# Attention scores in blocks of two pairs of key tiles, and a first FFN block taken chunk by chunk

## The edit

Five parts. The scores of two consecutive pairs are issued together, the masks of the diagonal behind both, and the first score matmul waits for all four score banks; their stream has priority 0 instead of 2. The half-masked key tile of a diagonal pair is stored compactly, so that one exponential of 768 columns stands for two of 512 and 256. The two query halves leave their output banks by a copy each, and the first one's copy comes before the second half is complete. In the first block of both FFNs, the four products of a token tile go to four banks, row chunk by row chunk, each chunk as soon as its part of hT is there. At the start the casts of the first weights are all on GpSimd, the squares of the first norm on ScalarE and VectorE alone, and the first output weights are loaded after the second input block; the scheduler's model of the DMA starts at 4.5 us.

```diff
-        self.t_dma = 0.0
+        self.t_dma = 4.5
...
-                if b % 2 == 0:
-                    W.add((tag, "b", b // 2), wb[b // 2][:, 0:(4096 if b else 2048)], 4096 if b else 2048)
+                if b == 1:
+                    W.add((tag, "b", 0), wb[0][:, 0:2048], 2048)
+                elif b and b % 2 == 0:
+                    W.add((tag, "b", b // 2), wb[b // 2], 4096)
...
-                e = ("act", "dve", "pool", "act", "pool", "act", "dve", "pool")[k]
+                e = (("act", "dve") * 4 if done[0] == "f1" else ("act", "dve", "pool", "act", "pool", "act", "dve", "pool"))[k]
...
+                flags.add((*done, k))
...
+        f_all = pool_of(0, 1, 2, 3, 4, 5, 6)
...
                     if b == 0:
-                        yield flag((tag, "h", t))
-                    us, keys = held.setdefault(((b + 1) // 2, t), ([], []))
+                        bks = []
+                        for j in range(2):
...
+                            for half in range(2):
+                                yield f_all.free
+                                bks.append(f_all.get())
+                        for k in range(KC):
+                            yield flag((tag, "h", t, k))
+                            if tag == "f1":
+                                yield flag(("w0", k))
+                            for i in range(4):
+                                c = k * 512 + (i % 2) * 256 + (i // 2) * 128
+                                yield mm(bk(bks[i]), wt[:, c:c + 128], hs(t, k), k == 0, k == KC - 1, [wbk[k], hTb[t][k]],
+                                         [bkb[bks[i]]], TT)
...
-            for n, (h, qt, p) in enumerate(pairs):
-                pp, w = h % 2, n % 2
...
+            for n0 in range(0, len(pairs), 2):
+                two = [(n, *pairs[n]) for n in (n0, n0 + 1)]
...
+                            first = n == n0 and kk == 0 and m == 0
+                            ops.append(mm(o, dk[pp][pr, kt * 128:(kt + 1) * 128], dq[pp][pr, qt * 256 + q0:qt * 256 + 256],
+                                          kk == 0, True, [dkb[pp][kt // 4], dqb[pp][qt // 2]],
+                                          bkb[0:4] if first else [bkb[2 * w + m]], (256 - q0) // 2,
+                                          sig=(kk == 1 and not diag), group=False, rows=64))
...
+                for op in ops:
+                    yield op
+                for n, h, qt, p in two:
+                    w, e = n % 2, n % 3
+                    yield lambda: pv_done[0] >= n - 2
...
+                    if p < qt:
+                        yield act(ET[e][:, :], pw[w][:, :], AF.Exp, rd, [ETb[e]], 1024, scale=0.125)
+                    else:
+                        yield act(e3[:, :, 0:384], s3[:, :, 0:384], AF.Exp, rd, [ETb[e]], 768, scale=0.125)
...
-            yield cp(r4[:, half * 2:half * 2 + 2, :], p4[:, :, 0:258], [bkb[4], bkb[5]], [rawb[half]], 516)
-            o_free[0] = h * 8 + qt + 1
+            yield cp(r4[:, half * 2 + q, :], bk(4 + q)[:, 0:258], [bkb[4 + q]], [rawb[half * 2 + q]], 258)
+            o_free[q] = h * 8 + qt + 1
...
-            sch.spawn(d_score(), 2)
+            sch.spawn(d_score(), 0)
...
-                    sch.spawn(w_cast("act", (0, 2, 4, 6)), 2)
-                    sch.spawn(w_cast("pool", (1, 3, 5, 7)), 2)
+                    sch.spawn(w_cast(), 2)
```

More of the change, by code:

```diff
@@ L357, in pump, with there @@
             self.P.emit(self.load())
+    def there(self, tag):
+        k = self.where.get(tag)
+        return k is not None and (self.bufs[k].claimed or tag == self.plan[0])
     def take(self, tag):
@@ L566, in build_program @@
             for i in range(2):
-                t_, b_ = L.one(f"dU{i}", 4 * 258, F32, 2)
+                t_, b_ = L.one(f"dU{i}", 4 * 258, F32, 4)
                 dU.append(t_)
@@ L699, in norm @@
                           [xb(k), nrsb[j], b_const], [hTb[t][k]], TT)
+                flags.add((*done, k))
             nrs_s.put(j)
             flags.add(done)
-        f_in, f_out = pool_of(0, 1, 2, 3), pool_of(4, 5, 6)
+        f_in, f_out, f_all = pool_of(0, 1, 2, 3), pool_of(4, 5, 6), pool_of(0, 1, 2, 3, 4, 5, 6)
         sgf_s, uu_s = Slots(range(3)), Slots(range(20))
@@ L724, in outp @@
             def outp(pb, t, us, keys):
+                yield lambda: W.there((tag, "b", pb))
                 wt, wb = W.take((tag, "b", pb))
@@ L760, in ffn @@
             for b in range(11):
+                yield lambda: W.there((tag, "a", b))
                 wt, wb = W.take((tag, "a", b))
@@ L764, in ffn @@
                 for t in range(NT):
+                    us, keys = held.setdefault(((b + 1) // 2, t), ([], []))
                     if b == 0:
-                        yield flag((tag, "h", t))
-                    us, keys = held.setdefault(((b + 1) // 2, t), ([], []))
+                        bks = []
+                        for j in range(2):
+                            yield uu_s.free
+                            us.append(uu_s.get())
+                            keys.append((tag, "u", b, t, j))
+                            for half in range(2):
[9 more added lines that the diff above has]
+                                         [bkb[bks[i]]], TT)
+                        for j in range(2):
+                            sch.spawn(evac(bks[2 * j], bks[2 * j + 1], us[j], keys[j]), 0)
+                        pend.append(outp(0, t, us, keys))
+                        continue
                     for j in range(2):
@@ L1347, in build_program @@
         pairs = [(h, qt, p) for h in range(8) for qt in range(8) for p in range(qt + 1)]
-        s_done, pv_done, o_free = [0], [0], [0]
+        s_done, pv_done, o_free = [0], [0], [0, 0]
         def d_score():
@@ new lines, in d_score @@
+            for n0 in range(0, len(pairs), 2):
+                two = [(n, *pairs[n]) for n in (n0, n0 + 1)]
+                for n, h, qt, p in two:
+                    if p == 0:
+                        yield lambda: all(("dqk", h, t, c) in flags for t in range(qt // 2 + 1) for c in range(2))
+                ops = []
+                for n, h, qt, p in two:
+                    pp, w, diag = h % 2, n % 2, p == qt
+                    for kk in range(2):
+                        kt = 2 * p + kk
+                        q0 = 128 if (diag and kk == 1) else 0
+                        for m in range(2):
+                            pr = slice(m * 64, (m + 1) * 64)
+                            o = pw[w][:, m * 512 + kk * 256:m * 512 + kk * 256 + 256 - q0]
+                            first = n == n0 and kk == 0 and m == 0
[3 more added lines that the diff above has]
+                                          sig=(kk == 1 and not diag), group=False, rows=64))
+                for n, h, qt, p in two:
+                    w = n % 2
+                    for kk in range(2 if p == qt else 0):
+                        for m in range(2):
+                            c0 = m * 512 + kk * 256
+                            ops.append(mm(pw[w][:, c0:c0 + 128], identb, tri, False, True, [b_cbf], [bkb[2 * w + m]], 128,
+                                          sig=(kk == 1), group=False))
+                for op in ops:
+                    yield op
+                for n, h, qt, p in two:
+                    w, e = n % 2, n % 3
+                    yield lambda: pv_done[0] >= n - 2
+                    s3 = pw[w][:, :].rearrange("p (m c) -> p m c", m=2)
+                    e3 = ET[e][:, :].rearrange("p (m c) -> p m c", m=2)
+                    rd = [bkb[2 * w], bkb[2 * w + 1]]
+                    if p < qt:
+                        yield act(ET[e][:, :], pw[w][:, :], AF.Exp, rd, [ETb[e]], 1024, scale=0.125)
+                    else:
+                        yield act(e3[:, :, 0:384], s3[:, :, 0:384], AF.Exp, rd, [ETb[e]], 768, scale=0.125)
+                    s_done[0] = n + 1
@@ L1389, in d_out @@
                 if p == 0:
-                    yield lambda: o_free[0] >= h * 8 + qt
                     g, hl = h // 4, h % 4
@@ L1393, in d_out @@
                 yield lambda: s_done[0] > n
-                e3 = ET[w][:, :].rearrange("p (m c q) -> p m c q", m=2, c=2)
                 diag = p == qt
+                if diag and qt % 2 == 0:
+                    yield dO_s.free
+                    tile = dO_s.get()
                 for kk in range(2):
@@ L1401, in d_out @@
                             continue
+                        if kt == 0:
+                            yield lambda: o_free[q] >= h * 8 + qt
                         for m in range(2):
@@ L1404, in d_out, with d_tail @@
                             last = diag and kk == q
-                            yield mm(bk(4 + q)[:, m * 129:(m + 1) * 129], e3[:, m, kk, q * 128:(q + 1) * 128],
+                            c0 = m * 512 + kk * 256 + (0 if diag and kk == 1 else q * 128)
+                            yield mm(bk(4 + q)[:, m * 129:(m + 1) * 129], ET[w][:, c0:c0 + 128],
```

(24 more changed lines are left out.)

## The program it belongs to

```python
D_MODEL, SEQ, DIFF_HEADS, DIFF_D, D_FF = 1024, 2048, 8, 64, 2816

def swiglu_ffn(h, w_in, w_out):
    gate, up = jnp.split(h @ w_in, 2, axis=-1)
    return (jax.nn.silu(gate) * up) @ w_out

def diff_attention(q, k, v, lam):
    ...
        s = jnp.einsum('bhcqd,bhckd->bhcqk', qblk, kh).astype(jnp.float32) * scale
        qpos = start + jnp.arange(Q_BLOCK)
        s = jnp.where(kpos[None, :] <= qpos[:, None], s, NEG)
        p = jax.nn.softmax(s, axis=-1)
        a = p[:, :, 0] - lam * p[:, :, 1]                                 # (B,H,QB,S)
        return jnp.einsum('bhqk,bhke->bhqe', a.astype(vh.dtype), vh)

def reference(x, mem, positions, ...):
        x = x + FFN_RES * swiglu_ffn(rms_norm(x, g_ffn1[l]), w_ffn1_in[l], w_ffn1_out[l])
        h = rms_norm(x, g_mix[l])
        rq, rk, rv, rg, dq, dk, dv, mq, gates = jnp.split(h @ w_in[l], offsets, axis=-1)
        ...
        y = (gt[:, :, 0] * (ret @ w_br_ret[l])
             + gt[:, :, 1] * (dif @ w_br_diff[l])
             + gt[:, :, 2] * (mo @ w_br_mem[l]))
        x = x + y @ w_o[l]
        x = x + FFN_RES * swiglu_ffn(rms_norm(x, g_ffn2[l]), w_ffn2_in[l], w_ffn2_out[l])
```

## Baseline

| | |
|---|---|
| median of 3 runs | 2467.73 us (lowest 2467.56) |
| profiled execution | 2463.74 us |
| span of its slowest core | 2462.5 us |
| granted TensorE clock, mean of the cores | 0.994 to 0.995 |
| PE, DVE, ACT busy | 2376.0, 1265.3, 979.5 us (96, 51, 40%) |
| chain that ended last | PE 91%, DVE 4%, ACT 3%, issue 1%, DMA 1% |

### One profiled run, no edit

One profiled execution on the slowest core, in us unless ns is written; L12 is line 12 of the kernel. 1 busy time (PEld: TensorE's weight loads), 2 busy tenths in 40 slices (PEclk: granted clock), 3 DMA queues, 4 the chain that ended last, 5 costly groups with the idle time before them and its releaser, 6 DMA issues.

```text
span 2462.5 us, 34634 instructions; the slowest of 8 cores (2459.7 to 2462.5 us)
## 1 busy us (share of the span) xinstructions
PE 2376.0 (96%) x13559; PEld 1140.9 (46%) x13824; DVE 1265.3 (51%) x2403; ACT 979.5 (40%) x1717; POOL 152.3 (6%) x181
## 2 busy tenths in 40 slices
PE   5999999999999999999999999899999999999998
PEld 2444444444444444454444455455554444444443
DVE  5486334486566563113444666566664573343344
ACT  4211110246666664134721576688872121101110
POOL 3000000110000000000000111111100110000000
PEclk9999999999999999999999999999999999999999
DMA  8221221340220203232112100110024312111203
GB/s 229 47 44 25 52 41 33 99 103 18 35 46 7 52 1 69 49 72 52 24 19 54 26 2 1 20 34 2 2 36 103 95 35 52 37 34 33 52 18 137
DMA packets 17292, 116.16 MB, mean 47 GB/s; under 512 B 2160, under 2 KB 2416, under 8 KB 5872
## 3 DMA queue, kind: packets, MB, share of 16 engines
q0 software_dynamic: 10512, 75.50, 17.1%
q1 hardware_dynamic: 6624, 38.44, 4.4%
HBM read 172.66 MB, written 16.78 MB: 77 GB/s over the span
## 4 chain that ended last, share of the span: by engine, by line
PE 91%; DVE 4%; ACT 3%; issue 1%; DMA 1%; SPq 0%; POOL 0%; DVEq 0%; POOLq 0%; ACTq 0%
PE pw L593 90%; ACT ET L604 1%; PE pw L597 1%; DMA xT<-x 1%; DVE hT L608 0%; ACT nrs L604 0%; DVE dU L608 0%; DVE qraw L627 0%; DVE dn L608 0%; ACT sgt L604 0%; DVE dU L627 0%; ACT L604 0%; DVE rets L608 0%; ACT stbf L604 0%; ACT nsq L604 0%
## 5 line engine op out<-in xcount | busy, mean ns | idle before, releaser
L593 PE MATMUL pw<-hT,wbuf 128*128 128x512 bf16 x4720 | 1147.2, 380 | 24.5 <-DVE hT L608 5.8
L593 PEld LDWEIGHTS pw<-hT,wbuf 128*128 128x128 bf16 x4864 | 468.8, 98 | 579.3 <-issue 56.2
L604 ACT ACTIVATE sgf<-pw 128x512 f32<-128x512 f32 x176 | 105.0, 597 | 716.0 <-PE pw L593 690.0
L593 PE MATMUL pw<-uu,wbuf 128*128 128x512 bf16 x1386 | 334.3, 380 | 1.5 <-DVE uu L616 0.2
L604 ACT ACTIVATE ET<-pw 128x1024 bf16<-128x1024 f32 (+2 forms) x352 | 284.9, 830 | 70.9 <-PE pw L593 66.7
L593 PE MATMUL pw<-wbuf,hT 128*128 128x512 bf16 x1233 | 306.5, 379 | 1.9 <-issue 0.3
L616 DVE TENSOR_TENSOR uu<-pw,sgf 128x512 bf16<-128x512 f32 x176 | 121.7, 692 | 291.7 <-PE pw L593 271.9
L593 PEld LDWEIGHTS pw<-uu,wbuf 128*128 128x128 bf16 x1408 | 138.0, 98 | 166.9 <-issue 2.3
L593 PEld LDWEIGHTS pw<-wbuf,hT 128*128 128x128 bf16 x1280 | 121.0, 98 | 131.7 <-issue 5.9
L593 PE MATMUL pw<-Vd,ET 128*128 128x129 bf16 x2176 | 168.6, 220 | 6.2 <-ACT ET L604 3.1
L608 DVE SCALAR_TENSOR_TENSOR xT<-pw,xT 128x512 f32<-128x512 f32 x192 | 131.2, 690 | 76.6 <-PE pw L593 73.1
(11 more groups left out here) (129 smaller groups left out, 2244.7 us busy)
## 6 DMA issues: line engine op xcount, KB each, us to landing
wbuf<-w_in POOLq DMA_DIRECT2D x26, 1024.0 KB, 10.3
wbuf<-w_ffn_in POOLq DMA_DIRECT2D x21, 1024.0 KB, 9.3
wbuf<-w_ffn_out POOLq DMA_DIRECT2D x10, 1024.0 KB, 9.6
xs<-xT SPq DMA_DIRECT2D x4, 2048.0 KB, 13.5
xT<-x SPq DMA_DIRECT2D x6, 1024.0 KB, 23.4
wbuf<-w_br_ret POOLq DMA_DIRECT2D x4, 1024.0 KB, 9.4
wbuf<-w_mem_kv POOLq DMA_DIRECT2D x4, 1024.0 KB, 11.4
x2l<-xs SPq DMA_DIRECT2D x2, 2048.0 KB, 14.3
```

The lines of the kernel that those rows point to most:

```text
L593: return Op("pe", lambda e: e.matmul(out, lhsT=lhsT, rhs=rhs, start=start, stop=stop, **kw), reads, writes, n / 2400.0 + 0.003, 0.17, sign ...
L604: return Op("act", lambda e: e.activation(out=out, in_=in_, func=func, **kw), reads, writes, c, 0.08, fuse=("accum_out" not in kw), tab=TA ...
```

## On the chip

Run time went down by 1.4%.

| | before | after |
|---|---|---|
| median | 2467.67 us | 2432.3 us (2431.69 to 2433.13, 4 runs) |
| ratio | | 0.9857, 95% interval 0.9838 to 0.9876 |
| span of core 2 in the profiled execution | 2462.5 us | 2429.4 us |
| first score matmul starts | 1379.2 us | 1370.7 us |
| x is loaded back, behind the attention | 1871.7 us | 1835.0 us |

The account below looks back on a forecast made before the run. TensorE was taken to bound the attention stage. Fewer turns, waits given back and the start summed as -30 + 8 - 8 = -30 us, giving 2438 us, range 2418 to 2458.

Parts of the forecast that it names:

- The main cause: Attention, TensorE: blocks of two pairs mean fewer changes between 64 and 128 rows, removing about 30 us.
- The price of a turn: Attention, TensorE: about 0.10 us into 64 rows and 0.11 us back, 0.21 us per round trip.
- The number of turns: Attention: one round trip for each of 288 pairs before, 144 with blocks of two.
- The new wait: Attention: a block's first score waits for both exponentials of the block before; 8 us taken off the gain.
- The forecast's net of 22 us: Attention: about 30 us saved on turns, less 8 us for TensorE waits.
- The strongest way to slower: Attention: ScalarE's stop of 0.5 us per block, 72 us over the stage, is covered by nothing, giving 2502 us.
- The start: Between 20 and 75 us: TensorE's waits for squares and hT shrink, recovering about 8 of 15 us.
- The other parts of the change: Attention: the merged diagonal exponential and the split copy of the outputs were forecast to give little.

## Review

### Why the prediction was right

**The main cause: fewer turns of TensorE between 64 and 128 rows.** The attention, from its first score to the load of x behind it, went from 492.5 to 464.3 us. With the blocks of two pairs alone, and the priority of their stream, put into the kernel before it took 463.4 us, and the whole kernel 2437.1 instead of 2467.6 us. With the scores on all 128 rows, where there is no turn, the stage took 486.6 us in the kernel before and 486.0 us with the whole change: take the turns away, and the change has nothing left to save there. The forecast had taken this cause from the starts in the trace, and it held.

**The price of a turn** was forecast as 0.21 us for the way in and back, worked out from the pace of neighbouring matmuls. The kernel without turns measures it: at one place each, 0.56 (which the forecast read as 0.55) against 0.45 us for the way in and 0.33 against 0.22 us for the way out, 0.22 us together. Over all turns of the attention, on core 0, the median late start is 0.10 us in and 0.11 us out, and 0.01 us of that stands on all 128 rows as well, so 0.20 us. The Trainium skill, TensorEngine Tiling (Array Packing), section Key Properties, says that changing the tiling mode drains TensorE. The trace agrees as far as it can show this: the weight load of the first matmul behind a change starts only 4 ns ahead of that matmul (median of 630 changes), while on all 128 rows the medians are 55 ns ahead of the scores and 107 ns behind them, beside the matmuls in front.

**The number of turns** was the term that was too small. The forecast counted one per pair before and one per block after, 288 and 144, and took 30 us off. The program's order has 320 and 148, since the scheduler had also put other matmuls between the scores of a pair. That is 172 fewer, 34 us at 0.20 us.

**The new wait** was forecast as 8 us given back, since the first score of a block waits for both exponentials of the block before. It came so: the recorded wait of TensorE for exponentials went from 5.1 to 12.4 us, 7.3 us more. The starts say the same on core 0, whose trace has all 13824 matmuls (core 2's lacks some 260) and whose attention takes 492.5 and 464.4 us:

| attention, core 0, us | before | after |
|---|---|---|
| columns of all matmuls, at 512 in 0.213 us | 385.1 | 385.1 |
| turns, at the median late start of each way | 67.5 | 32.0 |
| scores that start later than that | 1.9 | 9.9 |
| all other late starts | 38.0 | 37.3 |

(Between starts 512 columns take 0.216 us; the difference is in the last row.) So the turns gave 34 to 36 us, the waits ahead of scores took 8 us back, and all the rest moved by less than a microsecond in sum. The forecast's net of 22 us was too small by 6 us, for the turns that it did not count. The strongest way to slower, ScalarE's stop in each block covered by nothing, did not come: the recorded idle time of ScalarE ahead of the exponentials is 70.9 us before and 64.2 us after, so ScalarE was not held up more in all than it had been.

**The start** was forecast as 8 us. The first store of x behind the first FFN is issued at 460.2 instead of 468.6 us, 8.4 us earlier. TensorE's waits for squares and for hT between 20 and 75 us fell from 14.6 to 6.5 us, and its first FFN matmul starts at 17.3 us instead of 24.7 us. All three kernels with the new first block reach the attention at about 1370 us, all three without it at 1378 to 1379 us. Which of the parts at the start gives how much was not tried.

**Not foreseen: the end.** From the load of x to the end of the span the kernel takes 3.6 us more than before. The last matmul group starts 36.2 us earlier than before (2409.6 against 2445.8 us) but the span ends only 33.1 us earlier: the last stores of the output wait 11.1 us for one another instead of 8.2 us. From that load to the end the three kernels with the new first block take 592.9 to 594.4 us, the three without it 590.5 to 591.0 us; why was not tried.

**The clock** had little part in it. It was at its lower level, 1.2 GHz, for 6.8 us of the attention before, behind two standstills of TensorE of 1.2 us, and for 3.4 us after, behind two of 0.9 and 0.5 us, so at most 1.7 us of the 28.2 us is its doing.

**The other parts of the change** are worth nothing to the attention that the runs show: with the blocks and their priority alone it is 0.9 us shorter than with everything. With everything but the blocks the kernel took 2470.8 us, slower than before, although it has 276 turns instead of 320: on core 0 the late starts of the attention that are no turns grew from 40 to 60 us. Which of the parts does that without the blocks was not tried.

### What to carry to other kernels

Where matmuls of fewer rows alternate with full ones, count the changes of mode in the order that is really issued, price one from two neighbouring starts in the timeline, and group the small matmuls as far as their banks allow, if the wait for the banks can be filled. To test such a price, run the same matmuls in the full mode and see whether the doubled multiplying is paid back.
A scheduler that fills gaps will also split groups, so the program's count and not the loop's is the one to multiply by.

### What the runs showed of the hardware

A change between score matmuls of 64 rows and matmuls of 128 rows costs TensorE 0.10 us each way (medians over all 320 round trips of the kernel before, against the same kernel on all 128 rows). It does not show in the page's busy share, which reads 9 tenths in all but one slice of the attention, and hardly in the recorded waits, 25.4 us before and 24.1 us after. It shows in the distance between starts, and in the weight load of the first matmul behind the change, which starts 4 ns ahead of its matmul where it otherwise starts 55 or 107 ns ahead.

At 320 round trips for 288 pairs that uses up what running two halves side by side saves: on all 128 rows the scores multiply 58 us longer and the kernel takes 2461.6 us, against 2467.6 us (ratio 0.9986, 0.9963 to 1.0008). With 148 trips the halves pay: 2432.3 us against 2453.2 us on all rows.
